# A product-key search over 80 pair sums in place of 256, inside a hybrid decoder layer

## The edit

`pairs` formed all 16 x 16 sums of a head and searched those 256. With both lists sorted downwards, a sum in row a and column b (from 0) can only be among the best 16 where (a + 1)(b + 1) is at most 16. Now five groups of 16 sums are formed, for the four heads at once: row 0 with all 16 columns, row 1 with 16, rows 2 and 3 with 8 each, rows 4 to 7 with 4 each, rows 8 to 15 with 2 each. The search goes over these 80, and row and column are worked out from the place by shifts. The buffer `hot`, which shared the memory of `cand`, is a tile of its own.

```diff
+GROUPS = 5
...
-        self.cand, self.cleft = t.sb("cand", [P, B, K, K]), t.sb("cleft", [P, B, K * K])
-        self.left = self.cleft[:, :, 0:KEYS]
+        self.cand, self.cleft = t.sb("cand", [P, B, GROUPS * K]), t.sb("cleft", [P, B, KEYS])
...
-        self.hot = self.cand[:].rearrange("p h a b -> p (h a) b")
+        self.low, self.shift = t.sb("low", [P, B, K], U32), t.sb("shift", [P, B, K], U32)
+        self.hot = t.sb("hot", [P, B * K, K])[:]
...
         dve.tensor_copy(self.sif[:], self.si[:])
-        for i in range(B):
-            ins = dve.tensor_tensor(self.cand[:, i, :, :], sv[:, 2 * i, :].unsqueeze(2).to_broadcast([P, K, K]),
-                                    sv[:, 2 * i + 1, :].unsqueeze(1).to_broadcast([P, K, K]), ALU.add)
+        for m in range(GROUPS):
+            a, n = (0, 1) if m == 0 else (1 << (m - 1), 1 << (m - 1))
+            w = K // n
+            ins = dve.tensor_tensor(self.cand[:, :, m * K:(m + 1) * K].rearrange("p h (a b) -> p h a b", a=n),
+                                    sv[:, 0::2, a:a + n].unsqueeze(3).to_broadcast([P, B, n, w]),
+                                    sv[:, 1::2, 0:w].unsqueeze(2).to_broadcast([P, B, n, w]), ALU.add)
         self.link(ins)
-        self.top16(dve, [self.cand[:, i, :, :].rearrange("p a b -> p (a b)") for i in range(B)],
-                   [self.cleft[:, i, :] for i in range(B)],
+        self.top16(dve, [self.cand[:, i, :] for i in range(B)],
+                   [self.cleft[:, i, 0:GROUPS * K] for i in range(B)],
                    [self.cv[:, i, :] for i in range(B)], [self.ci[:, i, :] for i in range(B)])
...
-        dve.tensor_scalar(self.ab[:, 0, :, :], self.ci[:], 4, None, ALU.logical_shift_right)
-        self.link(dve.tensor_scalar(self.ab[:, 1, :, :], self.ci[:], 15, None, ALU.bitwise_and))
+        a, b, low, shift = self.ab[:, 0, :, :], self.ab[:, 1, :, :], self.low[:], self.shift[:]
+        dve.tensor_scalar(low, self.ci[:], 15, 16, ALU.bitwise_and, ALU.bitwise_or)
+        self.link(dve.tensor_scalar(shift, self.ci[:], 4, None, ALU.logical_shift_right))
+        self.link(dve.tensor_scalar(shift, shift, -1.0, 5.0, ALU.mult, ALU.add))
+        self.link(dve.tensor_tensor(a, low, shift, ALU.logical_shift_right))
+        self.link(dve.tensor_tensor(b, a, shift, ALU.logical_shift_left))
+        self.link(dve.tensor_tensor(b, b, low, ALU.bitwise_xor))
+        self.link(dve.tensor_scalar(b, b, 15, None, ALU.bitwise_and))
         self.link(dve.tensor_copy(self.abf[:], self.ab[:]))
```

More of the change, by code:

```diff
@@ L1355, in halves @@
         self.top16(dve, [self.scores[:, self.tt % 2, 2 * B * g + b + i, :] for i in range(B)],
-                   [self.left[:, i, :] for i in range(B)],
+                   [self.cleft[:, i, :] for i in range(B)],
                    [self.sv[:, b + i, :] for i in range(B)], [self.si[:, b + i, :] for i in range(B)])
```

## The program it belongs to

```python
def peer(xn, w_pq, sub_keys, expert_u, expert_v):
    B, L, D = xn.shape                                   # 512 tokens of 1024 are kept
    q = (xn @ w_pq).reshape(B, L, PEER_HEADS, 2, PEER_HALF)
    s = jnp.einsum('blhpc,hpkc->blhpk', q, sub_keys)     # two halves a head, 128 scores each
    sv, si = lax.top_k(s, PEER_TOPK)                     # first search: best 16 of 128
    cand = (sv[..., 0, :, None] + sv[..., 1, None, :]).reshape(B, L, PEER_HEADS, 256)
    cv, ci = lax.top_k(cand, PEER_TOPK)                  # second search: best 16 of 256
    i1 = jnp.take_along_axis(si[..., 0, :], ci // PEER_TOPK, axis=-1)
    i2 = jnp.take_along_axis(si[..., 1, :], ci % PEER_TOPK, axis=-1)
    experts = i1 * N_KEYS + i2
    gates = jax.nn.softmax(cv, axis=-1)
    ...
    h = jnp.einsum('ped,pd->pe', expert_u[eb], xb)
    return jnp.einsum('pe,ped->pd', jax.nn.gelu(h, approximate=False) * gb, expert_v[eb])
```

## Where the time went without the edit

| | |
|---|---|
| median of three runs | 2166.26 us (2165.37 to 2169.97) |
| the profiled execution's own time, and its span | 2166.16 us, 2164.3 us |
| busy share of PE, DVE, ACT, POOL | 76%, 61%, 27%, 30% |
| mean granted clock of PE | 0.862 |
| DVE busy from 560 to 640 us, in 80 us | 77.8 us |
| DVE busy from 1440 to 1480 us, in 40 us | 39.3 us |
| from 1560 to 2160 us: DMA share, GB/s | 0.99, 410 |
| waits of DVE for gathered rows, 536 to 650 us | none |
| waits of DVE for gathered rows, 1350 to 1545 us | 14.6 us in 6 waits |
| second searches (the subtraction that follows one): first, last | at 498.6 and 1500.4 us |

### Profiler output for the unedited kernel

One profiled execution on the slowest core, in us unless ns is written; L12 is line 12 of the kernel. 1 busy time (PEld: TensorE's weight loads), 2 busy tenths in 40 slices (PEclk: granted clock), 3 DMA queues, 4 the chain that ended last, 5 costly groups with the idle time before them and its releaser, 6 DMA issues. The chain is left out here.

```text
span 2164.3 us, 20085 instructions
## 1 busy us (share of the span) xinstructions
PE 1638.8 (76%) x6211; PEld 1008.6 (47%) x6211; DVE 1310.0 (61%) x2892; ACT 576.2 (27%) x1532; POOL 659.1 (30%) x531
## 2 busy tenths in 40 slices
PE   7878857897567866868478879955577787787877
PEld 6668735675225643757245556522233333333323
DVE  4246643128995857988677455898455554555553
ACT  2212232112233624233357322321111111111111
POOL 0000000003242434334334332323445554455550
PEclk9959975798798987989768889977799999999998
DMA  4200000236787968667579789975799999999996
GB/s 164 74 1 1 1 30 0 91 134 276 304 342 323 375 262 344 229 268 292 206 275 331 303 358 359 339 309 225 316 420 420 421 420 420 421 420 421 420 420 283
DMA packets 88204, 596.22 MB, mean 275 GB/s; under 512 B 11268, under 2 KB 14468, under 8 KB 16952
## 3 DMA queue, kind: packets, MB, share of 16 engines
q0 software_dynamic: 73728, 536.90, 61.8%
q1 hardware_dynamic: 13240, 57.46, 7.3%
q10 hardware_dynamic: 1152, 0.81, 0.1%
HBM read 593.04 MB, written 2.10 MB: 275 GB/s over the span
## 5 line engine op out<-in xcount | busy, mean ns | idle before, releaser
L196 POOL DMA_INDIRECT ring<-in_expert_uv,idx x272 | 357.9, 1316 | 1162.7 <-DVE gates L1400 507.6
L1655 PE MATMUL acc<-big_ring,big_diag 128*128 128x512 f32 x960 | 472.8, 651 | 142.6 <-ACT big_diag L1642 142.6
L283 PE MATMUL acc<-ring,diag 128*128 128x512 f32 x784 | 395.8, 655 | 109.7 <-ACT diag L266 87.3
L1619 DVE CUSTOM_DVE_ANT_0 big_ring<-big_ring,y 128x1024 f32<-128x1024 f32 x240 | 293.9, 1226 | 279.1 <-DMA big_ring<-in_expert_uv,stage 279.1
L1655 PEld LDWEIGHTS acc<-big_ring,big_diag 128*128 128x128 f32 x960 | 194.2, 208 | 421.3 <-issue 230.2
L1600 POOL DMA_INDIRECT big_ring<-in_expert_uv,stage x240 | 295.4, 1231 | 279.8 <-PE acc L1655 237.7
L235 DVE CUSTOM_DVE_ANT_0 ring<-ring,y 128x1024 f32<-128x1024 f32 x272 | 322.4, 1222 | 55.3 <-DMA ring<-in_expert_uv,idx 53.7
L283 PEld LDWEIGHTS acc<-ring,diag 128*128 128x128 f32 x784 | 158.2, 211 | 305.3 <-issue 304.3
L1638 ACT ACTIVATE big_acts<-big_dots 128x4 f32<-128x4 f32 x60 | 12.3, 205 | 502.2 <-DVE big_dots L1619 502.2
L1454 PE MATMUL key_banks<-xnT,w_blocks 128*128 128x256 f32 x512 | 119.5, 388 | 1.6 <-DVE xnT L1498 1.6
L257 ACT ACTIVATE acts<-dots 128x2 f32<-128x2 f32 x136 | 27.4, 202 | 325.2 <-DVE dots L235 286.7
(11 more groups left out here) (284 smaller groups left out, 1972.3 us busy)
## 6 DMA issues: line engine op xcount, KB each, us to landing
w_blocks<-in_w_in SPq DMA_DIRECT2D x18, 1024.0 KB, 6.6
w_blocks<-in_w_pq SPq DMA_DIRECT2D x16, 1024.0 KB, 5.9
w_blocks<-in_w_out SPq DMA_DIRECT2D x8, 1024.0 KB, 7.1
ring<-in_expert_uv,idx POOLq DMA_INDIRECT x272, 8.7
big_ring<-in_expert_uv,stage POOLq DMA_INDIRECT x240, 27.4
h<-in_x SPq DMA_DIRECT2D x4, 512.0 KB, 5.9
keysT<-in_keysT SPq DMA_DIRECT2D x2, 1024.0 KB, 4.8
out<-h SPq DMA_DIRECT2D x4, 512.0 KB, 3.1
```

What stands on the lines that cost most here:

```text
L196: pool.indirect_dma_start(self.ring[:, k, :], None, self.uv, row).then_inc(self.full[k], 16)
L283: mm = pe.matmul(self.acc[:, a * 512:(a + 1) * 512], self.diag[:, m % DRING, :], self.ring[:, k, D + a * 512:D + (a + 1) * 512], start=ins ...
L1619: dve.tensor_tensor_reduce(out=ring[:, k, 0:D], in0=ring[:, k, 0:D], in1=xn[:, tt, :], scale=1.0, scalar=0.0, op0=ALU.mult, op1=ALU.add, a ...
L1655: mm = pe.matmul(acc[:, n * 512:(n + 1) * 512], diag[:, k, :], ring[:, k, D + n * 512:D + (n + 1) * 512], start=False, stop=False, skip_gr ...
```

## Forecast, written ahead of the run

VectorE was taken to bound the kernel almost everywhere the second searches run: 3.66 us (search) plus 0.75 (sums) less 1.2 (shifts) gives 3.2 a call, seven of eight counting, 22 us, hence 2144 us, range 2138 to 2152.

## Measured

The kernel now needs 0.87% less time.

The changed kernel takes 2147.82 us (median of 9 runs, 2142.65 to 2157.94); the kernel before took 2165.37 us beside it (9 runs, 2162.95 to 2169.97). The ratio is 0.9913, with a 95% interval of 0.9898 to 0.9927, so 18.8 us less (15.8 to 22.1). The profiled execution took 2148.12 us.

The account below looks back on a forecast made before the run.

Parts of the forecast that it names:

- the second search is a chain on VectorE: Where the second searches run, VectorE is full almost everywhere; shortening its chain there ends the stage earlier.
- The search is linear in its width: Second search: 0.0208 us per element of width, so 7.87 us over 256 becomes 4.21 over 80, saving 3.66.
- The sums: Sums before the second search: four instructions of 256 (1.43 us) become five of 64 (0.6 to 0.7), saving about 0.75.
- The shifts: Working out row and column: five added linked instructions of 64, at 0.22 us or a little more, 1.2 us lost.
- One call of eight is hidden: Window from 1350: the call runs beside TensorE busy 20.00 of 20 us; VectorE waits for its scores later.
- The gather leaves room: Second-search stages: the gather is second limit, but the nine-row ring and pauses between stages leave the few us needed.
- waits for no gathered row while the choice goes on: Where the second searches run, almost everywhere: VectorE is full without waiting for gathered rows, as in the window at 1430.
- The DMA share of 0.92 to 1.01: Stages with second searches: the gather's DMA share, given as the reason it is the second limit there.
- seven calls were priced at 3.2 us: Second search: each call 3.2 us shorter net, eight calls 25.6 us; one hides, the other seven count, 22 us.
- the clock between the two choices: 700 us between the choices: a granted clock 4% lower would cost 28 us, ending at 2172; chance of slower 0.02.

## Afterwards

### Why the prediction was right

The prediction was 2144 us with 2138 to 2152 as its range, a gain of 22 us; the time is 2147.82 us, and the ratio puts the gain at 18.8 us (15.8 to 22.1). The main cause of the gain is the one named: the second search is a chain on VectorE that nothing else hides in seven of its eight calls, and each call got 3.1 us shorter (in the first, from the start of the sums to the first use of row and column, 10.06 us fell to 6.96). The number that shows it: in the two stretches that hold these seven calls, from 489 to 655 us and from 1397 to 1549 us in the kernel before, the trace of the changed kernel is 11.0 and 9.3 us shorter, 20.3 us in all; a second trace of each kernel gives 10.9 and 10.1. With the change in the last four calls alone the second of the two was 9.3 us shorter and the first unchanged, and the time fell by 9.3 us (6.1 to 12.6).

**The search is linear in its width.** The prediction drew a line through a search over 128 (5.21 us for four heads) and one over 256 (7.87) and read 4.21 us at 80. Measured: 4.21. With the old row and column instructions kept and only the search made narrow, the kernel took 2137.67 us, 29.7 us less by the ratio (23.8 to 35.7), against 7 x 4.33 = 30 expected. The slope of 0.0208 us for four heads and five passes is 1.04 ns for each element of a pass. The Trainium skill, "Vector Engine (DVE) Microarchitecture Reference", section "Measured stream behaviour on trn2", gives 1.0417 ns per column for built-in one- and two-source operations; the trace agrees, and shows it for the search instructions too.

**The sums.** Five instructions of 64 in place of four of 256 were put at 0.6 to 0.7 us; they took 0.76, four-dimensional operands and all. A tenth of a microsecond off.

**The shifts cost what a linked instruction costs.** Put at 1.2 us a call; measured 1.24, and with the five instructions alone added to the kernel before it took 2176.78 us, 9.3 us more by the ratio (6.5 to 12.1), 8.7 in the two open stretches of the trace. Of the 30 us that the narrow search gives, the shifts take 9 back.

**One call of eight is hidden, but in another wait than the one named.** The prediction said so from a window in which TensorE is busy 20.00 of 20 us, and let VectorE lose the gain in its wait for scores. With the old search put back in that call alone the kernel took 2148.38 us, the ratio 0.9914 against 0.9913. VectorE was then 3.1 us further behind after the call, and had the next scores only 0.5 us later, as much as it had been behind ahead of the call. The wait for the scores was 2.7 us in the changed kernel and 2.8 with the call put back; the gain went into the waits for gathered rows ahead of it, 7.45 us against 4.63. TensorE is the limit as named, since GpSimd issues these gathers when TensorE has added a row, and those issues came 0.5 us apart in the two kernels.

**The gather leaves room.** It did: with the narrow search alone, 30 us shorter, VectorE still did not wait for a row in the first full stage of choices (565 to 637 us). That VectorE "waits for no gathered row while the choice goes on" was read too broadly from one window, though. In the kernel before it waits 8.0 us in six waits between the first and the second call, and 9.9 us after the eighth call, the 16 us ahead of the last loop's first row not counted. The gain came through because these waits hardly changed: in the two traces of the changed kernel they were 9.0 and 8.6 us, and 9.5 us in both. The DMA share of 0.92 to 1.01 holds for full stages alone; in the kernel before it was 0.30 from 550 to 570 us and 0.32 from 1410 to 1430.

**Off in size: seven calls were priced at 3.2 us, 22 us in all, and gave 20.3.** The net gain of a call is 3.10 us, which makes 21.7; the remaining 1.4 are two small losses in the choice of part 0. The stretch from the first call to the second gave 2.1 us, since one gathered row came with a wait of 2.20 us where such waits were 1.26 before (2.5 us of gain in two other traces of that stretch; with the narrow search alone 4.5 us, where 4.3 were expected); and the fourth call gave 2.7, since some of the short shifts and casts ran slower beside GpSimd's gather issues (below).

**Not in the sum: the clock between the two choices.** It was the prediction's way to the slow side, at 28 us; it showed itself at a few, with no share that could be put down to the change. The stretch between the choices took 742.3 us in one trace of the kernel before and 749.2 in another, 746.2 and 750.1 in two of the changed kernel, and 745.8 to 747.6 in four more versions, whether the stretch began 20 us earlier or 5 us later. At one place of it the same work takes 20.4 us at a granted clock of 0.99 or 24.4 us at 0.80. The spread within one kernel (7 us) is nearly as wide as that over all (8 us), and a late start did not shorten it. What stays open is whether the 2.7 us between 20.3 us in the traces and 17.6 us between the medians are more than this spread; the interval of the ratio holds both.

### What to carry to other kernels

A search by repeated passes over a vector costs its width in each pass, five passes here, so pruning what cannot win pays five times, and the price is a line through two widths that the profile already has. Count what decoding the pruned layout adds as linked steps, each at 0.22 to 0.26 us here for four heads at once, where an unlinked one of this size steps by 0.12. And before multiplying a gain by the number of calls, look at each call's window: here the one call beside a full TensorE gave nothing.

### What the runs showed of the hardware

The shifts and masks (TENSOR_SCALAR) and casts (CAST) of the choice were held up when they began late in a gather issue of GpSimd, and ended just after it. The timeline of the changed kernel, fourth call, GpSimd's two issues and the DVE instructions beside them:

```profile
622.52 0.94 POOL L199 DMA_INDIRECT ring<-in_expert_uv,idx  x1 [0.78 <-PE acc L286]
...
623.02 0.19 DVE L1379 TENSOR_SCALAR low<-ci 128x64 uint32<-128x64 uint32 x1
623.12 0.35 DVE L1380 TENSOR_SCALAR shift<-ci 128x64 uint32<-128x64 uint32 x1
...
624.24 0.94 POOL L199 DMA_INDIRECT ring<-in_expert_uv,idx  x1 [0.78 <-PE acc L286]
624.26 0.24 DVE L1384 TENSOR_TENSOR ab_i<-ab_i,low 128x64 uint32<-128x64 uint32 x1
...
624.76 0.47 DVE L1386 CAST ab_f<-ab_i 128x128 f32<-128x128 uint32 x1
```

The shift took 0.35 us where it takes 0.19, and ended at 623.47, the issue at 623.46. The cast took 0.47 where it takes 0.23, and ended at 625.23, the issue at 625.18. In the eight traces 33 of these shifts, masks and casts were longer than 0.27 us, up to 0.43 and 0.47. Every one of them began in the last 0.42 us of an issue and ended 0.02 to 0.06 us after it. The 28 that began earlier in an issue kept their time, 0.20 us at most for the shifts and masks and 0.22 for the casts. Other kinds were not held up: the 75 TENSOR_TENSOR of 128x128 that began in the last 0.42 us of an issue took 0.30 us at most, as outside one, and the 227 dot products there 1.23 us. The price is up to 0.4 us in the calls that it hits.

The Trainium skill, "SBUF — State Buffer", section "SBUF: two separate sides", describes a pair of ports that is locked for a whole instruction either by GpSimd or by VectorE in a fast mode, the other being blocked. The ends just after the issue's end agree with such a block. That the early ones in an issue went on unhindered does not agree with a block over the whole issue, and no run here shows in which mode the instructions ran or took the gather away.
